# Gate stage of a product-key expert layer: one-hots in two wide VectorE operations, gates multiplied in by ScalarE

**Profiler page.** One profiled execution on the slowest core, in us unless ns is written; L12 is line 12 of the kernel. 1 busy time (PEld: TensorE's weight loads), 2 busy tenths in 40 slices (PEclk: granted clock), 3 DMA queues, 4 the chain that ended last, 5 costly groups with the idle time before them and its releaser, 6 DMA issues. The chain is left out here.

```text
span 2107.3 us, 31252 instructions
## 1 busy us (share of the span) xinstructions
PE 1809.5 (86%) x9906; PEld 1610.7 (76%) x9906; DVE 1415.1 (67%) x3291; ACT 735.7 (35%) x992; POOL 594.5 (28%) x521
## 2 busy tenths in 40 slices
PE   1787978998577899999788998998959999999995
PEld 1785956774476888988778988988848888888884
DVE  1222423332323777777779999999879999999995
ACT  3221112220414333333344454544423333333333
POOL 0000053000003443434423333333333333333330
PEclk9998965559697989999989999999979999999997
DMA  4221173124102333332389999999999999999992
GB/s 146 81 76 67 41 216 97 50 50 169 72 33 94 109 125 105 116 122 100 109 280 356 338 354 347 350 339 335 355 332 405 402 385 388 383 384 385 391 384 79
DMA packets 204394, 471.45 MB, mean 224 GB/s; under 512 B 26944, under 2 KB 109376, under 8 KB 201786
## 3 DMA queue, kind: packets, MB, share of 16 engines
q1 hardware_dynamic: 133242, 241.56, 32.6%
q0 software_dynamic: 50944, 178.96, 22.8%
q10 hardware_dynamic: 20160, 50.34, 6.1%
HBM read 406.95 MB, written 61.32 MB: 222 GB/s over the span
## 5 line engine op out<-in xcount | busy, mean ns | idle before, releaser
L221 PE MATMUL hp<-x2hi,uhi 128*128 128x384 f32 x1024 | 368.8, 360 | 39.3 <-POOL ulo L1017 31.3
L222 PE MATMUL hp<-x2lo,uhi 128*128 128x384 f32 x1024 | 355.1, 347 | 0.0
L223 PE MATMUL hp<-x2hi,ulo 128*128 128x384 f32 x1024 | 353.8, 345 | 0.0
L221 PE MATMUL va<-vhi,ahi 128*128 128x512 f32 x768 | 299.9, 390 | 20.8 <-DVE alo L1658 20.8
L222 PE MATMUL va<-vlo,ahi 128*128 128x512 f32 x768 | 299.7, 390 | 0.0
L223 PE MATMUL va<-vhi,alo 128*128 128x512 f32 x768 | 299.6, 390 | 0.0
L1674 POOL DMA_INDIRECT gathered<-in_v_experts,idx_row x160 | 185.9, 1162 | 324.1 <-DVEq L1629 288.7
L1379 POOL DMA_INDIRECT gathered<-in_u_rows,idx_row x160 | 169.8, 1061 | 299.8 <-DVE hrow L1434 199.1
L221 PEld LDWEIGHTS hp<-x2hi,uhi 128*128 128x128 f32 x1024 | 201.2, 196 | 45.3 <-POOL ulo L1017 33.6
L1013 ACT ACTIVATE uhi<-uw 128x1024 fp32r<-128x1024 f32 x128 | 135.5, 1059 | 231.2 <-PE hp L223 145.6
L1603 ACT ACTIVATE vhi<-vw 128x1024 fp32r<-128x1024 f32 x128 | 136.1, 1063 | 215.6 <-PE va L223 205.1
(11 more groups left out here) (287 smaller groups left out, 3464.8 us busy)
## 6 DMA issues: line engine op xcount, KB each, us to landing
uw<-in_u_experts SPq DMA_DIRECT2D x128, 512.0 KB, 5.4
vw<-in_v_experts SPq DMA_DIRECT2D x128, 512.0 KB, 8.2
hidden_values<-gelu_out ACTq DMA_DIRECT2D x128, 192.0 KB, 5.0
gate_matrix<-gst ACTq DMA_DIRECT2D x12, 2048.0 KB, 11.1
hd<-hidden_values SPq DMA_DIRECT2D x32, 768.0 KB, 8.2
gt<-gate_matrix SPq DMA_DIRECT2D x32, 768.0 KB, 13.0
pw<-in_w_qk SPq DMA_DIRECT2D x16, 512.0 KB, 4.3
qw<-in_w_query SPq DMA_DIRECT2D x16, 512.0 KB, 4.2
```

Source lines behind the costliest of these rows:

```text
L221: nc.tensor.matmul(out, a_hi, b_hi, start=first, stop=False)
L222: nc.tensor.matmul(out, a_hi, b_lo, start=False, stop=False)
L223: return nc.tensor.matmul(out, a_lo, b_hi, start=False, stop=last)
```

**Old kernel.**

- time, median of 3: 2105.46 us (2103.94 to 2107.15)
- profiled execution: its time / its span: 2109.19 us / 2107.3 us
- granted TensorE clock, mean: 0.898
- TensorE matmul busy: 1809.5 us (86%)
- VectorE busy: 1415.1 us (67%)
- ScalarE busy: 735.7 us (35%)
- GpSimd busy: 594.5 us (28%)
- gate stage: `ggp` matmuls first to last: 1068.9 to 1512.5 us

**Reference program.**

```python
def block(xt):
    q = (xt @ w_query).astype(jnp.float32).reshape(PEER_BLOCK, PEER_HEADS, D_QUERY)
    s1 = jnp.einsum("thc,nc->thn", q[..., :half], k1)
    s2 = jnp.einsum("thc,nc->thn", q[..., half:], k2)
    v1, i1 = lax.top_k(s1, PEER_TOPK)
    v2, i2 = lax.top_k(s2, PEER_TOPK)
    ...
    top, pos = lax.top_k(cand, PEER_TOPK)
    eidx = jnp.take_along_axis(cidx, pos, axis=-1)
    g = jax.nn.softmax(top, axis=-1)
    hid = jnp.einsum("thkd,td->thk", u_tab[eidx], xt)
    a = g * jax.nn.gelu(hid, approximate=False)
    return jnp.einsum("thk,thkd->td", a, v_tab[eidx])
```

**Modification.** VectorE builds the one-hots of four tokens with two operations on 512 columns, both from broadcast views, in place of eight on 128 columns. The gate is no longer multiplied in there: ScalarE does it in place in `og`, one activation per token with the gate as scale, for the group two ahead of the one that it evicts next. TensorE waits for ScalarE's multiplies in place of VectorE's one-hots. VectorE builds three groups ahead of the loop instead of two, in the same ring of four. The last turn of ScalarE's loop is taken out of the loop, as it scales no group of a next turn; GpSimd's copy of the next chunk of indices and gates waits for ScalarE.

```diff
-            RING, AHEAD = 4, 2
+            RING, AHEAD = 4, 3
...
-                        pe.wait_ge(s["oh"], j * N2 + i + 1)
+                        pe.wait_ge(s["scaled"], j * N2 + i + 2 * GR + 1)
                         pe.wait_ge(s["ev"], j * N2 + i + 1)
                         for k in range(4):
                             last = nc.tensor.matmul(gp[i % 2][:, k], oh[:, i % RING, k], og[:, i % RING, k], start=True, stop=True)
...
-                    pool.wait_ge(s["part"], 2 * j + u + 1)
+                    pool.wait_ge(s["scaled"], (2 * j + u) * GR + GR)
                     nc.gpsimd.tensor_copy(chunkT[:, u], slotT[:, :, bass.ds((2 * j + u) * CH, CH)]).then_inc(s["cut"], 1)
...
-                    for k in range(4):
-                        col = lambda q: chunkT[:, u, q, 4 * r + k:4 * r + k + 1]
-                        nc.vector.tensor_scalar(oh[:, i % RING, k], iota[:], col(1), None, ALU.is_equal)
-                        last = nc.vector.tensor_scalar(og[:, i % RING, k], iota[:], col(0), col(2), ALU.is_equal, ALU.mult)
-                    last.then_inc(s["oh"], 1)
-                    if r == GR - 1:
-                        dve.wait_ge(s["oh"], j * N2 + i + 1)
-                        dve.sem_inc(s["part"], 1)
+                    places = iota[:].unsqueeze(1).broadcast_to([P, 4, P])
+                    key = lambda q: chunkT[:, u, q, 4 * r:4 * r + 4].unsqueeze(2).broadcast_to([P, 4, P])
+                    nc.vector.tensor_tensor(og[:, i % RING], places, key(0), ALU.is_equal)
+                    nc.vector.tensor_tensor(oh[:, i % RING], places, key(1), ALU.is_equal).then_inc(s["oh"], 1)
...
-                with act.Fori(0, NI) as j:
+                act.sem_inc(s["scaled"], 2 * GR)
+
+                def scale_by_gate(j, i):
+                    u, r = groups[i]
+                    act.wait_ge(s["oh"], j * N2 + i + 1)
+                    for k in range(4):
+                        last = nc.scalar.activation(og[:, i % RING, k], og[:, i % RING, k], ACT.Copy,
+                                                    scale=chunkT[:, u, 2, 4 * r + k:4 * r + k + 1])
+                    last.then_inc(s["scaled"], 1)
+
+                def turn(j, last_turn):
...
                     def group(i):
+                        if i + 2 < N2:
+                            scale_by_gate(j, i + 2)
+                        elif not last_turn:
+                            scale_by_gate(j + 1, i + 2 - N2)
                         u, r = groups[i]
                         if r == 1 and u == 1:
                             store(j, 0)
...
+                scale_by_gate(0, 0)
+                scale_by_gate(0, 1)
+                with act.Fori(0, NI - 1) as j:
+                    turn(j, False)
+                turn(NI - 1, True)
```

More of the change, by code:

```diff
@@ L1321, in build @@
             tp = gp[0][:].rearrange("p a n -> p (a n)")[:, :TD]
-            names = ("tr", "trev", "cut", "oh", "mm", "ev", "part", "x2p", "tab", "idx", "dot", "hrow", "act")
+            names = ("tr", "trev", "cut", "oh", "mm", "ev", "scaled", "x2p", "tab", "idx", "dot", "hrow", "act")
             s = {n: sem("g_" + n) for n in names}
@@ L1412, in _ @@
                 dve.sem_inc(s["dot"], ROW)
-                dve.sem_inc(s["part"], 2)
                 dve.sem_inc(s["ev"], 2)
```

**Forecast.** VectorE was taken to bound the gate stage; of its 9 us saving per turn, at most 7 us could be had before TensorE limits. Turns of 71 instead of 75 us, 24 us less in all, gave 2081 us, range 2067 to 2102 us.

**Effect.** The edit cost 2.6% of the run time.

| | before | changed |
|---|---|---|
| time, median | 2105.36 us (4 runs) | 2159.31 us (4 runs, 2158.29 to 2161.25) |
| ratio to before, 95% interval | | 1.0257 (1.0239 to 1.0275) |
| gate stage, first to last `ggp` matmul | 443.6 us | 490.3 us |
| VectorE busy, 1140 to 1440 us | 289.9 us | 223.6 us |
| ScalarE busy, 1140 to 1440 us | 148.9 us | 192.5 us |

The account below looks back on a forecast made before the run.

Parts of the forecast that it names:

- What limits the stage before: Gate stage: VectorE is the limit, busy 146.5 of 150 us in two turns, while TensorE has 13.9 us idle.
- What VectorE saves: One-hots per group: 1.15 to 1.3 us instead of 1.81, about 53 us over 96 groups, 9 us per turn.
- TensorE and the transfers as the next limit: Gate stage: TensorE needs 68 us per turn, DMA 67 us at 394 GB/s; at most 7 us per turn gained.
- The late landings of gathered rows: Gathers landing after 8 us, at worst 13.3 us, have five dot products, some 14 us, to hide behind.
- ScalarE's added work: Four multiplies per group, about 0.27 us each at 128 columns: 16 groups add 17 us per turn.
- Which fits: ScalarE's added 17 us fit beside its 37 us per turn, though the multiplies can delay the high parts.
- The way named for a slower result: ScalarE's waits for one-hots delay GELU and high parts over 1 us per tile: turn 77 us, 2117 us; slower 0.10.

Follow-up runs that it names:

- the one with the short multiply: The changed kernel, but ScalarE multiplies only one element of each group by a gate instead of 4 x 128 columns; 2106.66 us in one run.

**Why the prediction was wrong.**

**The main cause.** The gate stage is six turns of 12 u tiles, 72 tiles in all. The change closed a chain of waits in each tile: ScalarE's high part, VectorE's low part, VectorE's one-hots, ScalarE's four multiplies, the eviction, GELU, the next high part. It takes 6.84 us per tile and all engines follow it, where a tile took 6.16 us before (443.6 us over 72 tiles). ScalarE asked for the one-hots of a group that VectorE builds in the same tile, behind the low part that waits for ScalarE. The same work without that dependence is faster than before: with the multiplies one group ahead instead of two the kernel took 2086.8 us, and with VectorE's one-hots moved ahead of the low part 2071.3 us, against 2105 us before and 2159.3 us as changed. A spare 0.6 us operation put into the chain, on an engine that was busy 75% of the time, lengthened the stage by 42 us, 0.58 us per tile.

**What limits the stage before: right.** The prediction read VectorE as the limit at 98% busy. With the chain opened, the relief reached the end: the stage took 408.0 us instead of 443.6 us, and the kernel 34 us less.

**What VectorE saves: right.** It put two wide comparisons at 1.15 to 1.3 us per group in place of 1.81 us. They start 0.60 us apart, so 1.20 us. VectorE's busy time over the program fell by 56.1 us (1415.1 to 1359.0), where 53 us were forecast. By the Trainium skill, "VectorE: DVE Perf Modes", section "The perf-mode tier table", an fp32 operation with two tensors moves one element per cycle, while one with a scalar operand can move two. This trace shows 685 ns for 512 columns, and 283 ns for 128 columns of the old form: the gain came from four times fewer operations, not from a faster one.

**TensorE and the transfers as the next limit: borne out once the chain was open, but not what bound the changed kernel.** The prediction put TensorE's work at 68 us per turn and expected turns of 71 us. The stage reached 68 us per turn, 408.0 us over six turns, with VectorE's one-hots moved ahead of the low part; TensorE was then busy 287 of 300 us and the DMA share was 0.99, and which of the two holds was not isolated. In the changed kernel a turn took 82 us with TensorE idle for a sixth of it, and the DMA share fell to 0.87. The late landings of gathered rows, which the prediction weighed, cost the changed kernel nothing: VectorE's idle time ahead of its dot products was 0.0 us.

**ScalarE's added work: the total was right.** One multiply of 128 columns was put at 0.27 us from activations without a per-partition factor. It took 0.387 us, but in a row they overlap, and four took 1.18 us instead of 1.08 us. ScalarE's busy time over the program rose by 98.7 us (735.7 to 834.4), 16.5 us per turn, where 17 us were forecast. The work alone did no harm: the kernel at 2071.3 us does all of it.

**"Which fits": the step that failed.** The prediction added ScalarE's busy time (37 + 17 us in a turn of 75 us) and found that it fits; it noted that the multiplies lie two groups ahead of their matmuls but could delay the high parts. It counted the distance to the consumer, TensorE, but not to the producer: three groups of one-hots built ahead, minus two groups asked ahead, leave one in hand, and between two high parts ScalarE takes up one or two groups, so that it always reaches one whose one-hots stand behind the high part that it has just made. Busy shares can't show this; ScalarE is at 64% and VectorE at 75% in the changed kernel. The way named for a slower result was this one, ScalarE waiting for one-hots and holding back the high parts. It was given one chance in ten and too small a size, 77 us per turn and 2117 us; the measured turn took 82 us. The delay of a tile was put at over 1 us without adding up the chain once around, which gives 6.84 us per tile and so 82 us per turn. The wait is periodic: it stands between one high part and the next in 70 of the 72 tiles, and 124.5 us of ScalarE's time go into it.

The Trainium skill, "Perfetto Trace Analysis", section "Optimizing Scalar/DVE Operations", says that with a saturated VectorE it may make sense to hand work to ScalarE. The runs here agree under a condition: the same handover cost 54 us with the closed chain and gained 34 us (2105 to 2071.3 us) without it.

**What to carry to other kernels.**

When a step of one engine's loop is moved to another in-order engine, write down for one period who waits for what, in program order, and look for a circle that comes back within the same tile; its length is a lower bound for the period, whatever the busy shares say (6.84 us here, with the busiest engine at 83%). "Built n ahead" must be counted against how far ahead the new consumer asks, at the point of its program where it asks, here directly after the result that the producer itself waits for. The sign in a profile is two engines that each wait for the other in nearly every tile, while none is busy all the time; a second sign is that the periods become nearly equal. Moving the independent work ahead of the wait on the producer's side opened the chain here, with the same work on every engine.

**What the runs showed of the hardware.**

An activation with a per-partition factor in SBUF costs about 0.08 us more than one without. Copies of the kernel before, two without a factor and two with one (mean ns at the end of "busy us, mean ns"):

```profile
L1013 ACT ACTIVATE uhi<-uw 128x1024 fp32r<-128x1024 f32 x128 | 135.5, 1059 | 231.2 <-PE hp L223 145.6 <-DMA uw<-in_u_experts 50.4 <-ACT gelu_out L1033 35.2
...
L162 ACT ACTIVATE no_xs<-o,no_ssq 128x512 f32<-128x512 f32 x8 | 5.2, 708 | 1.1 <-DVE no_ssq L217 1.1
...
L162 ACT ACTIVATE na_xs<-h,na_ssq 128x1024 f32<-128x1024 f32 x4 | 4.5, 1137 | 1.1 <-DVE na_ssq L217 1.1
...
L141 ACT ACTIVATE xhi<-na_full 128x256 fp32r<-128x256 f32 x1 | 0.4, 416 | 1.6 <-DVE na_full L195 1.6
```

The rows with a factor, 1137 and 708 ns at 1024 and 512 columns, put 128 columns at 386 ns, an estimate along a straight line; the rows without one, 1059 and 416 ns at 1024 and 256 columns, put them at 309 ns. The multiplies of the changed kernel, then of the one with the short multiply (min/median/max ns):

```profile
L1492 ACT ACTIVATE og<-og,chunkT x384: 382/387/406, 1069.9 to 1558.3; 128x128 f32<-128x128 f32 x192
```

```profile
L1491 ACT ACTIVATE og<-og,chunkT x96: 276/295/298, 1069.8 to 1505.6; 128x1 f32<-128x1 f32 x96
```

One column costs 295 ns and 128 columns 387 ns, so most of a multiply of 128 columns is a fixed cost; back to back, four took 1.18 us from the first start to the next operation's, 0.295 us each. The Trainium skill, "ScalarE: Activation LUTs", section "What ACT_TABLE_LOAD costs", gives 186 ns plus 0.833 ns per column for immediate operands and about 93 ns more for each per-partition operand. The estimate from it for 128 columns is 386 ns, and the trace agrees with 387 ns; for one column it is 280 ns, against 295 ns measured.
